# The second 128-channel block of a 31-tap causal depthwise convolution goes from VectorE to GpSimd

### Which function is being tuned?

```python
SEQ, D_MODEL, CONV_B_WIDTH, CONV_B_K = 512, 1024, 256, 31

def _causal_dwconv(x, w):                      # each channel by itself
    k, c = w.shape
    return lax.conv_general_dilated(x, w[:, None, :], window_strides=(1,), padding=((k - 1, 0),),
        dimension_numbers=("NWC", "WIO", "NWC"), feature_group_count=c)

def _layer(x, ...):
    p = _rmsnorm(x, g_attn) @ w_in
    ...
    y_a = a_b * _causal_dwconv(a_c * a_h, w_conv_a)
    g = b_glu[..., :CONV_B_WIDTH] * jax.nn.sigmoid(b_glu[..., CONV_B_WIDTH:])
    g = _causal_dwconv(g, w_conv_b) + b_conv_b
    y_b = jax.nn.silu(_layernorm(g, ln_b_g, ln_b_b))
    o = _stick_breaking(heads(q), heads(k), heads(v))
    ...
    x = x + jnp.concatenate([y_a, y_b, y_c], axis=-1) @ w_out
    x = x + jnp.square(jax.nn.relu(_rmsnorm(x, g_ffn) @ w_ff1)) @ w_ff2
```

### What was edited?

VectorE keeps the taps of block 0. GpSimd makes block 1: the first tap by one `tensor_scalar` (product and bias), each of the other 30 by a `tensor_scalar` into a new tile `tap` (a product) and a `tensor_tensor` (a sum). The order of the steps is now tap by tap, with the two blocks in turn, so that the last taps stand at the same place in the queues as before. The matmul of the layer norm waits for both engines.

```diff
@@ place_all
+        self.tap = place("tap", self.end, [S])
@@ second_mixers
         def conv_b():
-            for f in range(2):
-                for j in range(KB):
+
+            for j in range(KB):
+                for f in range(2):
                     self.conv_b_tap(f, j)
                     yield
@@ TensorProgram.norm_b_step
-            self.wait_ge("conv_b", 2 * KB)
+            self.wait_ge("conv_b", KB)
+            self.wait_ge("conv_b_pool", 2 * KB - 1)
@@ VectorProgram.conv_b_tap
-        out, source, w = k.cat[:, 2 + f, :], k.gb[:, f, j:j + S], k.wb[:, f, j:j + 1]
+        if f:
+            return
+        k = self.k
+        out, source, w = k.cat[:, 2, :], k.gb[:, 0, j:j + S], k.wb[:, 0, j:j + 1]
...
         else:
-            self.wait_ge("conv_b", KB * f + j)
+            self.wait_ge("conv_b", j)
             self.nc.vector.scalar_tensor_tensor(out, source, w, out, ALU.mult, ALU.add).then_inc(k.sem["conv_b"], 1)
@@ PoolProgram
+    def conv_b_tap(self, f, j):
+        if not f:
+            return
+        k = self.k
+        out, source, w = k.cat[:, 3, :], k.gb[:, 1, j:j + S], k.wb[:, 1, j:j + 1]
+        if j == 0:
+            self.wait_ge("zero_gb", 1)
+            self.wait_ge("load_wb", 16)
+            self.wait_ge("glu_made", 2)
+            self.nc.gpsimd.tensor_scalar(out, source, w, k.V("b_conv_b_2", 1), ALU.mult, ALU.add).then_inc(
+                k.sem["conv_b_pool"], 1)
+        else:
+
+            self.wait_ge("conv_b_pool", 2 * j - 1)
+            self.nc.gpsimd.tensor_scalar(k.tap[:, :], source, w, None, ALU.mult).then_inc(k.sem["conv_b_pool"], 1)
+            self.wait_ge("conv_b_pool", 2 * j)
+            self.nc.gpsimd.tensor_tensor(out, out, k.tap[:, :], ALU.add).then_inc(k.sem["conv_b_pool"], 1)
```

More of the change, by code:

```diff
@@ L208 @@
 og_hi_made og_lo_dve og_lo_pool mn_sig mixed mx_hi mx_lo_dve mx_lo_pool load_x1_0 load_x1_1 load_x1_2 load_x1_3 load_gain resid f_hi_made f_lo_made
-f_squared load_wa load_wb zero_ua zero_gb glu_sig glu_made conv_a conv_b nb_pe nb_dve nb_act z_raw sp_act sp_dve sp_rounded
+f_squared load_wa load_wb zero_ua zero_gb glu_sig glu_made conv_a conv_b conv_b_pool nb_pe nb_dve nb_act z_raw sp_act sp_dve sp_rounded
 cum_done a_made vals cat_o cat_hi cat_lo fin stored""".split()
@@ L2439, in conv_b_tap @@
             self.wait_ge("load_wb", 16)
-            self.wait_ge("glu_made", f + 1)
-            self.nc.vector.tensor_scalar(out, source, w, k.V("b_conv_b_2", f), ALU.mult, ALU.add).then_inc(
+            self.wait_ge("glu_made", 1)
+            self.nc.vector.tensor_scalar(out, source, w, k.V("b_conv_b_2", 0), ALU.mult, ALU.add).then_inc(
                 k.sem["conv_b"], 1)
         else:
-            self.wait_ge("conv_b", KB * f + j)
+            self.wait_ge("conv_b", j)
             self.nc.vector.scalar_tensor_tensor(out, source, w, out, ALU.mult, ALU.add).then_inc(k.sem["conv_b"], 1)
```

### What did one profiled run look like?

The page is one execution under the profiler, slowest core; times in us unless marked ns, Lnnn a source line. Parts: engine busy times, 40 slices in busy tenths (PEclk is TensorE's granted clock), DMA queues, the critical chain, the costliest instruction groups (busy, mean ns, idle before and its releaser), DMA issues.

```text
span 1553.2 us, 17854 instructions
## 1 busy us (share of the span) xinstructions
PE 1484.7 (96%) x7266; PEld 1193.7 (77%) x7266; DVE 696.3 (45%) x1129; ACT 624.8 (40%) x1162; POOL 135.4 (9%) x74
## 2 busy tenths in 40 slices
PE   6999989999999999999999997999879999999998
PEld 5878767666677788888888886877668888888886
DVE  5444423546532654332323345487634434334343
ACT  7334322565532464321313235455764423223222
POOL 0101110110001201010100101000000001000100
PEclk9999999999999999999999998999989999999999
DMA  6331222011121614222323212232101323133221
GB/s 214 102 109 56 80 108 82 28 42 54 55 68 59 226 55 136 96 95 82 109 81 121 83 55 83 82 109 68 41 28 60 119 80 122 61 102 108 89 74 54
DMA packets 38275, 135.02 MB, mean 87 GB/s; under 512 B 4897, under 2 KB 5281, under 8 KB 37937
## 3 DMA queue, kind: packets, MB, share of 16 engines
q1 hardware_dynamic: 38192, 133.88, 26.3%
HBM read 131.76 MB, written 2.10 MB: 86 GB/s over the span
## 4 chain that ended last, share of the span: by engine, by line
PE 87%; DVE 5%; ACT 5%; issue 2%; DMA 1%; SPq 0%; POOL 0%; DVEq 0%; ACTq 0%
PE bank L1201 12%; PE bank L1203 12%; PE bank L1202 12%; PE bank L1253 9%; PE bank L1255 9%; PE bank L1254 9%; PE bank L1234 3%; PE bank L1236 3%; PE bank L1235 3%; PE bank L1437 1%; PE bank L1463 1%; PE bank L1220 1%; PE bank L1222 1%; PE bank L1221 1%; PE bank L1449 1%
## 5 line engine op out<-in xcount | busy, mean ns | idle before, releaser
L1201 PE MATMUL bank<-h_hi,w_hi 128*128 128x512 f32 x848 | 333.7, 394 | 0.8 <-DVE cat L2453 0.8
L1202 PE MATMUL bank<-h_hi,w_lo 128*128 128x512 f32 x848 | 330.9, 390 | 0.0
L1203 PE MATMUL bank<-h_lo,w_hi 128*128 128x512 f32 x848 | 330.7, 390 | 0.0
L1558 ACT ACTIVATE w_hi<-w_raw 128x1024 fp32r<-128x1024 f32 (+2 forms) x227 | 229.8, 1034 | 250.5 <-PE bank L1255 192.6
L2003 DVE TENSOR_TENSOR w_lo<-w_raw,w_hi 128x1024 fp32r<-128x1024 f32 (+1 forms) x182 | 228.5, 1267 | 185.2 <-ACT w_hi L1558 185.1
L2495 POOL TENSOR_TENSOR w_lo<-w_raw,w_hi 128x1024 fp32r<-128x1024 f32 (+2 forms) x45 | 108.3, 2406 | 1043.5 <-ACT w_hi L1558 1043.5
L1201 PEld LDWEIGHTS bank<-h_hi,w_hi 128*128 128x128 f32 x848 | 159.6, 188 | 36.9 <-issue 2.9
L1203 PEld LDWEIGHTS bank<-h_lo,w_hi 128*128 128x128 f32 x848 | 159.6, 188 | 33.5
L1202 PEld LDWEIGHTS bank<-h_hi,w_lo 128*128 128x128 f32 x848 | 159.6, 188 | 32.4 <-issue 0.2
L1253 PE MATMUL bank<-w_hi,f_hi 128*128 128x512 f32 x432 | 168.2, 389 | 0.0
L1255 PE MATMUL bank<-w_lo,f_hi 128*128 128x512 f32 x432 | 168.1, 389 | 0.0
(11 more groups left out here) (256 smaller groups left out, 2039.3 us busy)
## 6 DMA issues: line engine op xcount, KB each, us to landing
w_raw<-in_wstream SPq DMA_DIRECT2D x224, 512.0 KB, 3.3
x<-in_x SPq DMA_DIRECT2D x8, 512.0 KB, 7.6
w_k<-in_w_k SPq DMA_DIRECT2D x1, 2048.0 KB, 8.3
w_v<-in_w_v SPq DMA_DIRECT2D x1, 2048.0 KB, 8.8
w_raw<-in_wstream SPq DMA_DIRECT2D x8, 256.0 KB, 2.9
out<-acc SPq DMA_DIRECT2D x8, 256.0 KB, 2.1
w_raw<-in_wstream SPq DMA_DIRECT2D x2, 444.0 KB, 4.2
con<-in_constants SPq DMA_DIRECT2D x1, 712.0 KB, 10.0
```

The source lines that it names most:

```text
L1201: self.nc.tensor.matmul(o, hi[:, j, cols], in_hi[:, j, :], start=(j == 0), stop=False)
L1202: self.nc.tensor.matmul(o, lo[:, j, cols], in_hi[:, j, :], start=False, stop=False)
L1203: done = self.nc.tensor.matmul(o, hi[:, j, cols], in_lo[:, j, :], start=False, stop=(j == nk - 1))
L1558: return self.nc.scalar.activation(out, in_, function, **how)
```

### What were the times without the change?

| what | value |
|---|---|
| time of the profiled execution | 1555.0 us |
| its span in the profile | 1553.2 us |
| TensorE (PE) busy | 1484.7 us, 96% of the span |
| VectorE (DVE) busy | 696.3 us, 45%, 1129 instructions |
| ScalarE (ACT) busy | 624.8 us, 40%, 1162 instructions |
| GpSimd (POOL) busy | 135.4 us, 9%, 74 instructions |
| the chain that ended last | PE 87%, DVE 5%, ACT 5%, issue 2%, DMA 1% |
| mean granted TensorE clock | 0.987 |

### Did it help?

Slower: a run takes 0.99% more time than it did.

The changed kernel took 1574.32 us in the median of 4 runs (1566.82 to 1574.54), against 1556.2 us (1555.81 to 1558.77) before; the ratio is 1.0099, with a 95% interval of 1.0077 to 1.0122. The profiled execution took 1574.54 us, its span is 1572.7 us and its mean granted clock 0.979.

What follows compares the result with a forecast made beforehand. TensorE was taken to set the time; VectorE's and GpSimd's 123 to 135 us of mutually excluding work against 119 us of room made GpSimd 4 to 16 us late: 1556 + 9 = 1565 us, range 1553 to 1584 us.

Steps and rivals of the forecast that it cites:

- Slower by about 9 us, to 1565 us, through GpSimd's last sum: At the norm's first matmul: GpSimd's last sum comes 4 to 16 us late and TensorE's queue stands; slower, chance 0.67.
- The products at 0.8 to 1.2 us: GpSimd's block of the convolution: each of 31 products estimated at 0.8 to 1.2 us, beside 30 sums at 1.2 us.
- The norm's matmul at about 1113 us: TensorE's queue: the norm's first matmul starts at about 1113 us, an estimate, which leaves 119 us for both engines' work.
- All pairs of instructions exclude one another, so that 123 to 135 us of work must pass: VectorE and GpSimd in the convolution: VectorE's 52 us and GpSimd's 71 to 83 us add up if every pair excludes.
- VectorE's relief gives back 1 or 2 us: VectorE in the convolution: 31 taps, 23 us, leave it, and the lighter load gives back 1 or 2 us.
- Weight splits and attention steps late behind GpSimd's may add a few us: Beside the convolution: weight splits behind GpSimd's taps and VectorE's attention steps behind GpSimd's come late, adding a few us.
- The way to the other side (GpSimd ends in time, 1552 us): Convolution: exclusion only partial, GpSimd ends before 1113 us, TensorE's waits shorten by 3 to 5 us; faster, chance 0.12.

### Why was the prediction right, with numbers wrong that made up for each other?

**The main cause.** The change costs 13.4 us in the stretch with the convolution (from the first copy into `gb` to the first rounding of `cat`: 166.4 us before, 179.8 after) because TensorE, whose queue goes in order, stands 12.1 us at the layer norm's first matmul until GpSimd's last sum. GpSimd takes from 998.6 to 1119.7 us for its 31 taps and four weight splits, 121 us, and TensorE is at that matmul at 1107.6 us. Of the 121 us, 96 are GpSimd's instructions at the shortest seen, about 19 are what they took beyond that, as they and VectorE's held each other up, and about 7 are gaps. The rest of the 13.4 us goes with the slower clock after the stand (0.50 of full speed from 1111 to 1121 us): the norm's four matmuls took 3.69 us instead of 1.98, and TensorE needed about 2 us more from there to the end of the stretch; it had come to the matmul 0.4 us sooner in the stretch than before. With the norm three attention steps later in all queues, and GpSimd as slow as before, the wait fell to 1.2 us, the stretch to 166.3 us (166.4 before the change) and the ratio to 1.0003 (0.9989 to 1.0017); the same move without taps on GpSimd gave 0.9989 (0.9973 to 1.0005).

**Slower by about 9 us, to 1565 us, through GpSimd's last sum: right in direction and mechanism.** The time was 1574.32 us, within the range of 1553 to 1584 us. The profile's 19.5 us are 13.4 us of the change and 6.2 us from ahead of it, most of them in the attention of the first block, where the clock was granted at 0.83 instead of 0.97; a kernel with all taps on VectorE showed the same 0.83, and 25 later runs of the kernel before spread from 1553.37 to 1561.92 us, ten of them above 1560. The forecast had no term for that scatter, nor for the slower clock after the stand. That GpSimd came 12.1 us late, inside the forecast 4 to 16 us, was partly luck: the next three terms were each off, and the third made up for the other two.

**The products at 0.8 to 1.2 us: this term was too small.** They were priced with no row for a product on GpSimd. They took 1.94 us in the mean and never less than 1.56 us, while the sums, priced at 1.2 us, took 1.50 us and at least 1.26. GpSimd's work with the splits was forecast at 71 to 83 us, without what VectorE adds; at the shortest of each instruction it is 96 us, and it was busy 114.5 us (58.3 and 1.8 for the products, 44.9 for the sums, 9.5 for the splits). The product with its weight from a column is dear by its form on GpSimd: the same multiplication with two inputs had a median of 1.37 instead of 1.88 us. The Trainium skill, "GPSIMD Engine Reference", section "Key points", says that "For elementwise work, the DVE is structurally ~2× faster." The sum agrees (1.26 us at least, against 0.684 us for VectorE's subtraction of the same shape), the product doesn't (1.56 against 0.480 us for VectorE's product without bias), and one whole tap took 3.44 us against 0.752.

**The norm's matmul at about 1113 us: this was misread.** The row used was that of the norm's second four matmuls, which read `gb` and ran from 1114.3 us. The first four read `cat` and started at 1102.1 us, 11 us sooner than assumed. The room for GpSimd was thus not the 119 us of the sum but 109 us (998.6 to 1107.6 in the changed kernel).

**All pairs of instructions exclude one another, so that 123 to 135 us of work must pass: too simple.** It made up for the two errors above. Were the work of both engines strictly in turn, GpSimd's 96 us at its shortest and the 52 us that the forecast gave to VectorE would be 148 us, and the whole took 121. The timeline of the changed kernel, VectorE and GpSimd alone (start us, duration, instruction), shows pairs that do and one that hardly does:

```profile
1100.85 0.56 DVE L2478 SCALAR_TENSOR_TENSOR con<-bank,con 128x384 f32<-128x384 f32 x1 [0.94 <-ACT con L1561]
...
1102.22 0.55 DVE L2006 TENSOR_TENSOR sp_lo<-con,sp_hi 128x384 fp32r<-128x384 f32 x1
...
1102.43 1.50 POOL L2567 TENSOR_TENSOR cat<-cat,tap 128x512 f32<-128x512 f32 x1
...
1102.69 1.52 DVE L2432 TENSOR_SCALAR cat<-ua,con 128x512 f32<-128x512 f32 x1
...
1104.03 1.62 POOL L2565 TENSOR_SCALAR tap<-gb,con 128x512 f32<-128x512 f32 x1
...
1104.25 1.85 DVE L2435 SCALAR_TENSOR_TENSOR cat<-ua,con,cat 128x512 f32<-128x512 f32 x2
```

VectorE's product at 1102.69 takes 1.52 us instead of 0.48: it lasts to 1104.21, past the end of GpSimd's sum at 1103.93. That sum took 1.50 instead of 1.26 us; it had begun while VectorE's subtraction ran. GpSimd's product at 1104.03 lets VectorE's two taps by with little delay, 1.85 us for the pair that took 1.5. The other way round GpSimd's product is held too: with VectorE's taps left out, the products that had no VectorE instruction beside them took 1.56 to 1.57 us, and one that began during a VectorE weight split took 2.42 us and ended 1.43 us after it. And VectorE's instructions that read a PSUM bank are not stretched at all (`gain_row<-bank,gain_row`: 542 ns in the mean after, 551 before). This is as the Trainium skill has it in "GPSIMD Engine Reference", section "Key points": GpSimd contends with VectorE where VectorE's instruction has two SBUF inputs or runs in a 2-port mode. The trace agrees for two inputs and for the product of 0.48 us; it doesn't show which mode that product runs in.

**VectorE's relief gives back 1 or 2 us: right.** With GpSimd's 30 taps left out of the kernel altogether, the stretch was 2.0 us shorter than before and the ratio 0.9984 (0.997 to 0.9999). In the change even that was eaten: VectorE lost 31 instructions, about 23 us, and its busy time fell by 1.0 us, from 696.3 to 695.3, as what it kept was stretched (a tap from 752 to 1172 ns, a weight split of 128x1024 from 1335 to 1745 ns in the mean).

**Weight splits and attention steps late behind GpSimd's may add a few us: not in the change, but behind it.** TensorE's waits for VectorE's weight splits (`w_lo`) and for its subtraction in the attention (`sp_lo`) were 3.6 and 8.9 us after, 3.6 and 9.5 before. With GpSimd's last four taps left out the wait for GpSimd was gone, 2.8 us at VectorE's short convolution took its place, and the ratio was 1.0032 (1.0013 to 1.005), not 1. With GpSimd's product in the two-input form GpSimd was done about 9 us sooner, VectorE's taps took 1586 ns, and the ratio was still 1.0061 (1.0041 to 1.0081). So two costs lie one behind the other: the slower engine's length against a fixed place in TensorE's queue, and the time that VectorE stands for it.

**The way to the other side (GpSimd ends in time, 1552 us)** was closed, but not by GpSimd's own speed alone. Its 96 us at the shortest and its gaps of about 7 us are 103 us, an estimate from the times above, and the room was 109 us. What made it late on top was waiting for VectorE. VectorE's taps were the smaller part of that: with 30 of them left out GpSimd needed 4.3 us less from its first product to its last sum, the wait was still 9.2 us, and the kernel took 1569.93 us. In that run GpSimd was still busy 14 us above its shortest (110 us), and its trace shows the long products beside VectorE's weight splits and attention steps; no run took those away.

### What carries over to other kernels?

Before work is moved to an idle engine, take from the trace how long the receiving engine needs for it, with what the two engines hold each other up, and where in the busiest engine's queue its result is asked for; here 121 us met 109 us of room, and moving the asking instruction three attention steps back won back nearly the whole loss. Ask also what the move can win: here TensorE had 2.5 us of idle time in that stretch, and leaving out nearly half of the convolution was worth about 2.6 us. And two engines that hold each other up don't add up: a faster form of GpSimd's instruction passed most of the delay on to VectorE.

### What was not expected of the hardware?

- On GpSimd a 128x512 float32 product with a per-partition weight (`tensor_scalar`, 1.56 us at least, 1.88 in the median) is slower than a sum of two tensors (1.26 and 1.50), and than the same product as a `tensor_tensor` with the weight broadcast (1.03 and 1.37).
- The faster form stretches VectorE more: VectorE's taps went from 1172 to 1586 ns in the median with it.
- The holding up goes both ways: a GpSimd product that began during a VectorE weight split took 2.42 us instead of 1.57.
- The granted clock between 200 and 250 us was 0.97 in the profile of the kernel before and 0.83 in the seven others, though no edit touches that part, and what lies behind it came 2.6 to 6.3 us later. What decides it stays open.
